# Weight loads in pairs: DMAs of 2 MB with rows of 16 KB in place of DMAs of 1 MB with rows of 8 KB

**Trace summary.** The page is one execution under the profiler, slowest core; times in us unless marked ns, Lnnn a source line. Parts: engine busy times, 40 slices in busy tenths (PEclk is TensorE's granted clock), DMA queues, the critical chain, the costliest instruction groups (busy, mean ns, idle before and its releaser), DMA issues.

```text
span 916.5 us, 11597 instructions; the slowest of 8 cores (910.5 to 916.5 us)
## 1 busy us (share of the span) xinstructions
PE 768.3 (84%) x4605; PEld 626.8 (68%) x4605; DVE 535.9 (58%) x1123; ACT 264.6 (29%) x435; POOL 0.2 (0%) x4
## 2 busy tenths in 40 slices
PE   4299898799899879998799897999999955677775
PEld 3298798699899869998687775887799711232331
DVE  2775544523589976543699888988679832410000
ACT  2201000000211034210687657877621040030010
POOL 0000000000000000000000000000000000000000
PEclk9599999999999989999999999999989987989999
DMA  8999999999999999999999999999989999999997
GB/s 265 327 338 335 339 335 339 332 336 328 336 342 335 338 336 338 336 333 327 341 335 341 340 338 336 338 334 336 339 301 324 343 340 339 338 304 340 338 334 255
DMA packets 42251, 303.11 MB, mean 331 GB/s; under 512 B 4691, under 2 KB 5076, under 8 KB 5590
## 3 DMA queue, kind: packets, MB, share of 16 engines
q1 hardware_dynamic: 41760, 301.22, 97.5%
q10 hardware_dynamic: 438, 1.16, 0.5%
HBM read 302.10 MB, written 0.26 MB: 330 GB/s over the span
## 4 chain that ended last, share of the span: by engine, by line
DMA 53%; PE 27%; DVE 14%; ACT 3%; issue 2%; SPq 1%; ACTq 0%; DVEq 0%
DMA ring<-stream_in 50%; PE bank L614 13%; PE bank L727 5%; PE bank L728 4%; PE bank L729 4%; DVE ada_buf L1386 4%; DMA small<-small_in 2%; DVE ring_lo L1431 2%; DVE conv_out L1657 2%; DVE odd_taps L1657 2%; DMA ada_buf<-ada_in 1%; ACT w_hi L1095 1%; SPq L577 1%; DVE h L1416 0%; PE bank L758 0%
## 5 line engine op out<-in xcount | busy, mean ns | idle before, releaser
L614 PE MATMUL bank<-h,ring 128*128 128x128 f32 (+3 forms) x2176 | 309.8, 303 | 38.1 <-ACT h L1127 20.7
L614 PEld LDWEIGHTS bank<-h,ring 128*128 128x128 f32 x2176 | 300.7, 196 | 48.6 <-issue 19.6
L1386 DVE SCALAR_TENSOR_TENSOR ada_buf<-ada_buf,cond 128x1024 f32<-128x1024 f32 x144 | 171.4, 1218 | 42.2 <-DMA ada_buf<-ada_in 31.3
L1431 DVE TENSOR_TENSOR ring_lo<-ring,w_hi 128x1024 fp32r<-128x1024 f32 x132 | 155.1, 1220 | 20.3 <-ACT w_hi L1095 19.3
L1095 ACT ACTIVATE w_hi<-ring 128x1024 fp32r<-128x1024 f32 x132 | 135.6, 1062 | 56.8 <-DMA ring<-stream_in 32.9
L632 PE MATMUL bank<-ring,h 128*64 128x512 f32 (+2 forms) x384 | 78.1, 545 | 39.1 <-DMA ring<-stream_in 36.7
L727 PE MATMUL bank<-w_hi,h_hi 128*128 128x512 f32 x192 | 74.3, 387 | 13.6 <-DVE h_lo L1420 7.0
L632 PEld LDWEIGHTS bank<-ring,h 128*64 128x64 f32 x384 | 26.1, 143 | 85.6 <-DMA ring<-stream_in 50.7
L729 PE MATMUL bank<-ring_lo,h_hi 128*128 128x512 f32 x192 | 73.8, 384 | 0.0
L728 PE MATMUL bank<-w_hi,h_lo 128*128 128x512 f32 x192 | 73.4, 382 | 0.0
L614 PE MATMUL bank<-first_act,ring 128*128 128x192 f32 x352 | 59.9, 333 | 5.3 <-DMA ring<-stream_in 5.2
(11 more groups left out here) (204 smaller groups left out, 647.3 us busy)
## 6 DMA issues: line engine op xcount, KB each, us to landing
ring<-stream_in SPq DMA_DIRECT2D x214, 1024.0 KB, 31.7
ada_buf<-ada_in SPq DMA_DIRECT2D x72, 1024.0 KB, 32.9
ring<-stream_in SPq DMA_DIRECT2D x2, 512.0 KB, 7.6
x<-x_in ACTq DMA_DIRECT2D x1, 768.0 KB, 13.3
small<-small_in ACTq DMA_DIRECT2D x1, 290.5 KB, 19.8
out_x<-end_x SPq DMA_DIRECT2D x2, 128.0 KB, 1.7
mats<-ident_in ACTq DMA_DIRECT2D x1, 64.0 KB, 16.2
cond<-c_in ACTq DMA_DIRECT2D x1, 4.0 KB
```

Source lines behind the costliest of these rows:

```text
L614: mm = nc.tensor.matmul(out, ring[slot_at(b)][:, i, :], rhs, start=start, stop=stop)
L1386: V.scalar_tensor_tensor(w, w, 1.0, cond[:], ALU.mult, ALU.mult, accum_out=mods[:, i:i + 1]).then_inc(mod_cols.sem, 1)
L1431: V.tensor_tensor(ring_lo[slot_at(b)][:, i:i + HALF_BLOCK, :], ring[slot_at(b)][:, i:i + HALF_BLOCK, :], w_hi[g % HI_BUFS][:].bitcast(F32) ...
```

**Starting point.**

| what | value |
|---|---|
| span of the slowest core | 916.5 us (the cores: 910.5 to 916.5) |
| time of the profiled execution | 918.61 us |
| PE busy | 768.3 us (84%) |
| DVE busy | 535.9 us (58%) |
| ACT busy | 264.6 us (29%) |
| SyncE's DMA queue (q1) | 41760 packets, 301.22 MB, 97.5% of the 16 DMA engines' span |
| moved in all | 303.11 MB, mean 331 GB/s |
| chain that ended last | DMA 53%, PE 27%, DVE 14% |

**Task.**

```python
def reference(x, c, positions, ada_w, ada_b, ffn1_wi, ffn1_wo, w_in, w_gate, ...):
    cos, sin = rope_tables(positions)
    cond = jax.nn.silu(c)
    for l in range(DEPTH):                                   # 2
        mod = (cond @ ada_w[l] + ada_b[l]).reshape(b, 9, 1, 1024)
        sh1, sc1, g1 = mod[:, 0], mod[:, 1], mod[:, 2]
        ...
        h = modulate(rmsnorm(x, ffn1_norm[l]), sh1, sc1)
        x = x + 0.5 * g1 * swiglu(h, ffn1_wi[l], ffn1_wo[l])     # 1024 -> 2 x 2816 -> 1024
        h = modulate(rmsnorm(x, mix_norm[l]), sh2, sc2)
        y = hybrid_mixer(h, ...)      # attention, pooling, conv and short conv, gated, one projection
        x = x + g2 * y
        h = modulate(rmsnorm(x, ffn2_norm[l]), sh3, sc3)
        x = x + 0.5 * g3 * swiglu(h, ffn2_wi[l], ffn2_wo[l])
    return x
```

**Modification.** Two consecutive loads of PLAN become one DMA. On the host their two parts of each partition are laid side by side, so a partition's row is 16 KB in HBM, and in SBUF it fills two neighbouring slots. Of the 287 loads, 282 go in 141 pairs; the last five stay single. A pair is issued when both its slots are free, and both its loads count as landed together. The semaphores are 7 for pairs and 5 for single loads. The limit on what is under way now counts DMAs: from the last 41 on at most 3, from the last 21 on at most 2, and 3 for the singles after the first. No computation is changed.

```diff
@@ -95,6 +95,10 @@
 
 BLOCK = 16
 SLOTS = 14
+
+
+WIDE = SLOTS // 2
+SINGLES = 5
 FFN_TILES = 2 * FK * DK + FK * DK
 PROJ_TILES = 30 * DK
 BRANCHES = ("sc", "conv", "pool", "attn")
@@ -207,19 +211,26 @@
 def slot_plan():
 
     loads = load_order()
-    plan = [(kind, i, n % SLOTS, loads[n - SLOTS] if n >= SLOTS else None) for n, (kind, i) in enumerate(loads)]
-    return plan, {(kind, i): (slot, n // SLOTS + 1) for n, (kind, i, slot, _) in enumerate(plan)}
-
-
-PLAN, SLOT_OF = slot_plan()
-
-
-def under_way(at):
-
-
-
-    left = len(PLAN) - at
-    return 3 if left <= 32 else 4 if left <= 72 else None
+    plan = [(kind, i, n % SLOTS, loads[n - SLOTS] if n >= SLOTS else None)
+            for n, (kind, i) in enumerate(loads)]
+    pairs = (len(loads) - SINGLES) // 2
+    assert 2 * pairs + SINGLES == len(loads)
+    landing = [(m % WIDE, m // WIDE + 1) for m in range(pairs)] + [(WIDE + i, 1) for i in range(SINGLES)]
+    of = {(kind, i): (slot, *landing[n // 2 if n < 2 * pairs else n - pairs])
+          for n, (kind, i, slot, _) in enumerate(plan)}
+    return plan, of, pairs, landing
+
+
+
+PLAN, SLOT_OF, PAIRS, LANDING = slot_plan()
+
+
+def under_way(d):
+
+
+
+    left = len(LANDING) - d
+    return 3 if d > PAIRS else 2 if left <= 21 else 3 if left <= 41 else None
 
 
 class Signal:
@@ -245,11 +256,18 @@
 
 
         ring_at = place[0]
-        ring = [sb(f"ring{s}", [P, BLOCK, P]) for s in range(SLOTS)]
-        place[0] = ring_at
-        ring_lo = [sb(f"ring_lo{s}", [P, BLOCK, P], F32R) for s in range(SLOTS)]
-        place[0] = ring_at
-        ada_buf = [sb(f"ada_buf{s}", [P, ADA_BLOCK, D]) for s in range(SLOTS)]
+        slot_bytes = 4 * BLOCK * P
+
+        pair_buf = [sb(f"pair_buf{k}", [P, 2, slot_bytes // 4]) for k in range(WIDE)]
+        ring_end = place[0]
+        slot_of = [pair_buf[s // 2][:, s % 2, 0:BLOCK * P] for s in range(SLOTS)]
+        ring = [slot.rearrange("p (b n) -> p b n", b=BLOCK) for slot in slot_of]
+        ada_buf = [slot.rearrange("p (b n) -> p b n", b=ADA_BLOCK) for slot in slot_of]
+        ring_lo = []
+        for s in range(SLOTS):
+            place[0] = ring_at + s * slot_bytes
+            ring_lo.append(sb(f"ring_lo{s}", [P, BLOCK, P], F32R))
+        place[0] = ring_end
         x = sb("x", [P, DK, T])
         h_at = place[0]
         h = sb("h", [P, DK, T])
@@ -555,26 +573,38 @@
 
         @block.sync
         def _(sp):
-            for at, (kind, i, slot, before) in enumerate(PLAN):
-                allowed = under_way(at)
-                if allowed is not None and at >= allowed:
-                    first, nth = SLOT_OF[PLAN[at - allowed][:2]]
-                    sp.wait_ge(slot_loaded[first].sem, 16 * nth)
-                if before is not None:
-                    was, n = before
+            def hold(d):
+                allowed = under_way(d)
+                if allowed is not None and d >= allowed:
+                    load, nth = LANDING[d - allowed]
+                    sp.wait_ge(loaded[load].sem, 16 * nth)
+
+            def slot_free(n):
+                if PLAN[n][3] is not None:
+                    was, i = PLAN[n][3]
                     if was == "ada":
-                        sp.wait_ge(mod_cols.sem, ADA_BLOCK * (n + 1))
+                        sp.wait_ge(mod_cols.sem, ADA_BLOCK * (i + 1))
                     else:
-                        sp.wait_ge(blocks_used.sem, n + 1)
-                if kind == "ada":
-                    sp.dma_start(ada_buf[slot][:], io["ada"][i]).then_inc(slot_loaded[slot].sem, 16)
-                elif i == BLOCKS - 1:
-                    sp.dma_start(ring[slot][:, 0:BLOCK - DK, :],
-                                 io["stream"][i][:, 0:BLOCK - DK, :]).then_inc(slot_loaded[slot].sem, 16)
-                    sp.dma_start(ring[slot][:, BLOCK - DK:, :], io["stream"][i][:, BLOCK - DK:, :]).then_inc(
+                        sp.wait_ge(blocks_used.sem, i + 1)
+
+            for m in range(PAIRS):
+                hold(m)
+                slot_free(2 * m)
+                slot_free(2 * m + 1)
+                sp.dma_start(pair_buf[m % WIDE][:], io["pairs"][m]).then_inc(loaded[m % WIDE].sem, 16)
+            for i in range(SINGLES):
+                n = 2 * PAIRS + i
+                kind, b, slot, _ = PLAN[n]
+                assert kind == "weights"
+                hold(PAIRS + i)
+                slot_free(n)
+                if b == BLOCKS - 1:
+                    sp.dma_start(ring[slot][:, 0:BLOCK - DK, :], io["singles"][i][:, 0:BLOCK - DK, :]).then_inc(
+                        loaded[WIDE + i].sem, 16)
+                    sp.dma_start(ring[slot][:, BLOCK - DK:, :], io["singles"][i][:, BLOCK - DK:, :]).then_inc(
                         end_loaded.sem, 16)
                 else:
-                    sp.dma_start(ring[slot][:], io["stream"][i]).then_inc(slot_loaded[slot].sem, 16)
+                    sp.dma_start(ring[slot][:], io["singles"][i]).then_inc(loaded[WIDE + i].sem, 16)
             for c in range(2):
                 cols = slice(256 * c, 256 * c + 256)
                 sp.wait_ge(end_added.sem, c + 1)
...
@@ -609,8 +639,8 @@
 
                 b, i = divmod(tile[0], BLOCK)
                 if i == 0:
-                    slot, nth = SLOT_OF["weights", b]
-                    pe.wait_ge(slot_loaded[slot].sem, 16 * nth)
+                    slot, load, nth = SLOT_OF["weights", b]
+                    pe.wait_ge(loaded[load].sem, 16 * nth)
                 mm = nc.tensor.matmul(out, ring[slot_at(b)][:, i, :], rhs, start=start, stop=stop)
                 tile[0] += 1
                 if done is not None:
...
@@ -1999,9 +2029,12 @@
             np.tile(f["q_norm"][l], 2)[:, None], np.tile(f["k_norm"][l], 2)[:, None],
             np.repeat(f["attn_sinks"][l].reshape(2, QT), HD, axis=0)], axis=1))
     assert len(stream) == BLOCKS * BLOCK
+    weights = np.stack(stream).reshape(BLOCKS, BLOCK, P, P).transpose(0, 2, 1, 3).reshape(BLOCKS, P, BLOCK * P)
+    ada = f["ada_w"].transpose(0, 2, 1).reshape(-1, ADA_BLOCK, P, D).transpose(0, 2, 1, 3).reshape(-1, P, BLOCK * P)
+    loads = np.stack([(ada if kind == "ada" else weights)[i] for kind, i, _, _ in PLAN])
     shared = {
-        "stream": np.stack(stream).reshape(BLOCKS, BLOCK, P, P).transpose(0, 2, 1, 3),
-        "ada": f["ada_w"].transpose(0, 2, 1).reshape(-1, ADA_BLOCK, P, D).transpose(0, 2, 1, 3),
+        "pairs": loads[:2 * PAIRS].reshape(PAIRS, 2, P, BLOCK * P).swapaxes(1, 2),
+        "singles": loads[2 * PAIRS:].reshape(SINGLES, P, BLOCK, P),
         "c": f["c"].reshape(1, D),
         "small": np.concatenate([
             f["ada_b"].reshape(-1, P).T, *par,

```

More of the change, by code:

```diff
@@ L351, in trunk_program @@
         end_loaded = sig("end_loaded")
-        slot_loaded = [sig(f"slot_loaded{s}") for s in range(SLOTS)]
+        loaded = [sig(f"pair_loaded{k}") for k in range(WIDE)] + [sig(f"single_loaded{i}") for i in range(SINGLES)]
         blocks_used = sig("blocks_used")
@@ L1090, in hi @@
                 b, i = divmod(FFN_START[n] + half * HALF_BLOCK, BLOCK)
-                slot, nth = SLOT_OF["weights", b]
-                act.wait_ge(slot_loaded[slot].sem, 16 * nth)
+                slot, load, nth = SLOT_OF["weights", b]
+                act.wait_ge(loaded[load].sem, 16 * nth)
                 if g >= HI_BUFS:
@@ L1381, in ada @@
                     j, e = divmod(i, ADA_BLOCK)
-                    slot, nth = SLOT_OF["ada", j]
+                    slot, load, nth = SLOT_OF["ada", j]
                     if e == 0:
-                        dve.wait_ge(slot_loaded[slot].sem, 16 * nth)
+                        dve.wait_ge(loaded[load].sem, 16 * nth)
                     w = ada_buf[slot][:, e, :]
```

**Effect.** New time over old: 1.0082, so slower.

The changed kernel takes 926.52 us (median of 13 runs), the kernel before 916.80 us (12 runs): ratio 1.0082, 95% interval 1.0046 to 1.0118. It is slower by 0.8%, within 2%, and outside the predicted range of 887 to 923 us. A median holds all executions and a ratio only the undisturbed ones, so the two can differ. The experiments ran in three series, the first two on one chip and the third on another. There the kernel before takes as little as 905.4 us, so only ratios are compared with this result.

A forecast was written before the change was run, and what follows sets the result against it. The DMA engines were taken to bound the kernel, with VectorE and TensorE following. From 919 us, 14 us (a small part of 37) came off for fewer packets and 3 us were added for dry places: 908 us, range 887 to 923.

The forecast's parts named there:

- a cheaper transfer: DMA loads: same bytes in half as many data packets and end packets; about 14 us of a possible 37 us counted.
- a small loss at the edges: Where the line of loads runs dry, about 3 us, waiting for pairs may double this; 3 us added.
- the coarser landing is hidden: A pair's first half lands up to 3.1 us later; ten loads in line hide it, except where the line runs dry.
- The gain from fewer packets: Nine fewer packets per engine for each 2 MB; at most 37 us over 901 us of transfers, 14 us counted.
- The full effect: All fixed packet time saved on the DMA engines: 0.26 us of 6.2 us per 2 MB, 4%, or 37 us.
- The fixed 29 ns per packet: Packet cost beside its bytes, a rough straight-line estimate from queues q1 and q10 at the start, with 48 ns per KB.
- The doubt: Memory read by all cores may set DMA time per byte, leaving a gain near nothing; held for the likelier.
- The late start: Small inputs share engines with rows of twice the time; their 19.8 us grow by some 10 us while the ring feeds engines.
- strongest way to the other side: Packets cost nothing beside their bytes, and late start and dry places are not made up: 919 + 10 = 929 us.
- The dry place expected to double: Late stretch near TensorE's gapless 670 to 710 us, DMA down to 0.85: about 3 us dry, which may double.

The follow-up runs named there:

- the one wait alone: Kernel before, with TensorE also waiting for the neighbouring ada load (place 55) ahead of block 22, first output weights of the first FFN; ratio 1.005.
- all others but that one: Kernel before, each wait for a load also waiting for its pair neighbour, except at places 50 to 59 around block 22; ratio 1.0022.

**Why the prediction was wrong.**

The prediction was 908 us, a gain of 1.2%, from a cheaper transfer with a small loss at the edges; measured were 926.52 against 916.80 us, over the top of its range of 887 to 923.

**The main cause is that two loads now land together.** With DMAs of 1 MB and rows of 8 KB as before, and only the waits of the engines that use a load widened to its neighbour, the kernel takes 1.0099 times its time (1.0081 to 1.0117). With a pair issued as two DMAs of 1 MB once both slots are free, and each half used as it lands, it takes 1.0015 times (0.9969 to 1.0062). If only the semaphore of such a kernel is shared, so that both halves count as landed together, its lowest time goes from 908.8 to 919.3 us.

Landing by twos lengthens TensorE's waits; the one before the first FFN's output stage goes from about 4 to over 6 us. In the changed kernel two pairs of cores then go at a granted clock of 0.81 from 200 us on, their slots fill, and their DMA engines run dry: core 4 has 269 and 286 GB/s from 250 to 300 and 300 to 350 us, where core 1, which kept its clock, has 338 and 340, and they end at 928.1 and 908.2 us. With the landing by twos alone it is one pair that falls in the traced execution: it ends at 911.2 and 913.7 us, the six other cores at 903.5 to 908.1. So the landing is shown to make the loss, and most of the loss is seen on the cores whose clock fell. How a longer wait leads to the lower clock isn't shown.

**The step that failed is that the coarser landing is hidden.** The prediction saw that the first half of a pair lands with the second, up to 3.1 us later, and said "with ten loads in line that is hidden" but for some 3 us. Measured alone, the landing costs 1.0%, some 9 us. The line of loads hides how long a DMA takes. It can't hide that a load may be used later, since TensorE stands at the edge of what has landed in this stage: its wait of 3.6 to 4.6 us there was ended by a DMA in the kernel before already. The waits by themselves cost little, as cores 0 and 1 of the changed kernel show: they kept their clock in this stage and end at 911.6 and 908.2 us, and at 913.5 and 910.5 before. With the landing alone, on a faster chip, the six cores that kept it until 350 us end at 903.5 to 908.1 us, where cores of the kernel before end at 900.0 to 904.9 in its three fastest executions there, some 3 us earlier. What costs more is the lower clock on other cores, and the prediction had no term for a clock.

**The gain from fewer packets was too large.** The full effect was put at 0.26 us of 6.2 us per 2 MB, 4%, and about 14 us of it counted. Measured is 6.19 us before and 6.13 or 6.18 us after, 0 to 1%. All eight cores together moved 0.7% more in the same 200 us. On the chip of the first experiments eight cores with rows of 16 KB moved 545.2 MB in 200 us (the changed kernel with two loads swapped), and with rows of 8 KB 542.4 MB (landing by twos alone), 0.5% more. No run had rows of 16 KB without the landing by twos, so what they save in time isn't shown by itself. The fixed 29 ns per packet came from two queues that shared the engines in the first 24 us, and were no price of a packet alone. The doubt was right in size: fewer packets bring little. That the memory sets the time per byte isn't shown. In its section on bandwidth, the Trainium skill's page "DMA: Bandwidth & Descriptors" puts a core's share at about 358 GB/s while both cores of a pair stream, so that the HBM side binds. The 337 and 341 GB/s here lie under that and agree with it, but no run here shows where the limit sits.

**The late start was right in size, and right to be left out of the sum.** The small inputs landed after 29.9 in place of 19.8 us, as forecast from their packets taking turns with rows of twice the time. In its section "Queues, rings and completion order" the same page of the Trainium skill says that a DMA engine goes round the queues at packet granularity. The trace agrees: in the first 24 us of the changed kernel 395 packets of the large queue and 319 of the small one went, nearly one for one. With the small inputs issued late in the kernel before, at 29.5 us, the ratio was 0.9983 (0.9955 to 1.0011): the full ring feeds the engines meanwhile. The prediction's strongest way to the other side, 919 + 10 = 929 us, comes near the 926.52 us by luck, since the late start that it took for the cause costs nothing here.

**The dry place expected to double was the wrong one.** The prediction put some 3 us more on the stretch from 670 to 690 us, where the DMA share of core 7 was 0.85. It is 1.00 there after the change, on core 7 and on the slowest core alike. The dry stretch is at 250 to 350 us, and by the rates of core 4 it is worth 18.6 us, an estimate.

**What stays open** is why one pair of cores falls and another doesn't, and which pattern of waits is enough. With the one wait alone the ratio was 1.005 (1.0024 to 1.0077), with all others but that one 1.0022 (1.0005 to 1.0039), and in the latter two cores had the low clock behind waits of 4.1 and 4.4 us. The kernel before isn't free of slower pairs either: in five executions on the chip where landing by twos took 915.5 us it took 911.3 to 914.6 us, without a trace. Open too is why cores 6 and 7 of the changed kernel, with the clock of core 1 until 300 us, moved only 315 to 322 GB/s from 750 to 900 us and ended at 919.6 and 920.7 us.

**What to carry to other kernels.**

A larger DMA also makes the unit in which data can be used larger: price the landing, not only the packets, and look for each wait that the consumer has at the edge of what has landed. If the issue is to be coarse, let every part keep its own semaphore: here that alone brought the lowest time from 919.3 to 908.8 us. When all transfers are at their limit, look at the granted clock of each core as well: the slowest core is the time, and a mean over the cores, or a trace of a good one, hides it.

**What the runs showed of the hardware.**

The granted clock is 0.81 in every 10 us from 200 to 260 us on whole pairs of neighbouring cores (2 and 3, 4 and 5 of the changed kernel), while cores 0, 1, 6 and 7 are at 1.00 from 200 to 250 us. It is neither of the two levels of 1.2 and 2.4 GHz: 352 equal matmuls, with no wait of over 0.6 us between them, took 71.5 us on core 4 and 59.5 us on core 1, a factor of 1.20. In its part on the clock gate, in the note on a peak-current limiter, the Trainium skill's page "TensorE: Matmul & The Clock Gate" describes a third state of 13/16, 81.2% of 2.4 GHz, for a whole die once three of its cores run dense matmuls. The 0.81 agrees with that. The extent doesn't: here it was pairs, with cores 0 and 1 at 1.00 while 2 and 3 of the same die were at 0.81, and all eight cores of the kernel before ran the same stage at 0.97 to 1.00, so the measurement decides.

Five traces of eight cores had all of their landing by twos, with waits of over 6 us in or ahead of this stage, and 20 of their 40 cores were at 0.81 between 200 and 250 us. Of the 32 cores of four traces with a wait of at most 4.6 us it was 2, and of the 8 with the one long wait alone none. These are one execution of each kernel, so they are counts and no law.

A low clock cost much time only where it let the slots fill. In six of the traces 24 cores in all were at 0.80 to 0.82 from 350 to 450 us, with DMA shares of 0.99 or more there. One of them, in the kernel with the late start, ended at 904.9 us, the other seven at 901.6 to 904.6, and that kernel took 0.9983 times the time of the kernel before.
